# Four more places for raw weight blocks, and a new order of steps, in a one-layer hybrid encoder block

## What was changed

Four more places, of one block each, are open from the start: in the memory of `stage` (closed by the end of group `aq`, its first writer), `zraw` (closed by the fold of `gz`), `gate_b` (closed by the fold of `mgb`) and the scores `sc` with what follows them (closed by `values` or the first attention step, whichever comes first). As with the eight places in `kv_rest`, a block gets one only if it is done before the closing step, and the first writer waits for the last block that used it. `ORDER` and `INPUT` merge the same steps in another order, and which engine does some of the input's normalisation and affine, one convolution tap and one triangular matrix is changed (A is ScalarE, D is VectorE). The work itself is the same.

```diff
--- before.py
+++ after.py
@@ -53,11 +53,11 @@
 TAIL_OWN = P - OWN
 
 STATS_BY = "DDDA"
-XHAT_BY = "DDDA"
-
-TAP_BY = "AAADDAAAAAAAAAAA"
-TRI_BY = "DDDDDDDDDD"
-AFFINE_BY = ("AD", "AD", "AD", "DA")
+XHAT_BY = "ADDA"
+
+TAP_BY = "AADDDAAAAAAAAAAA"
+TRI_BY = "ADDDDDDDDD"
+AFFINE_BY = ("AD", "DA", "AD", "DA")
 
 
 B_BA = 0
@@ -89,7 +89,7 @@
 
 RAW = 6
 RING = 4
-MORE = {"early_k": 4, "early_v": 4, "h": 8, "kv": 2, "u": 1, "kdec": 1, "xd": 2, "att": 3, "work": 5, "whi": 1}
+MORE = {"h": 8, "kv": 2, "u": 1, "kdec": 1, "xd": 2, "att": 3, "work": 5, "whi": 1}
 
 C_IDENT, C_INCL, C_GT, C_ONES, C_PAIR, C_HALVES, C_LEVEL = range(7)
 META_LEVELS = META.bit_length() - 1
@@ -138,7 +138,7 @@
 
 
 
-INPUT = "s0 x0 t0z30 s1 a01 a00 x1 s2 t1 a10 a11 h1 h0 x2 s4 t2z1 a20z1 l1 a21z4 m0z2 w0 m1 h2 w1 l2 x4 t4 a40 h4 l4 s3 w2 x3 p00 l0 p01 t3 a31 a30 b0 h3 p10 l3 p11 c00 I w3 c10 C w4 b1"
+INPUT = "s0 s1 x0 t0z30 a01 a00 x1 s2 t1 a10 a11 h1 h0 x2 t2z1 s4 a20z1 l1 a21z4 m0z2 h2 w0 m1 l2 w1 x4 t4 a40 h4 l4 s3 l0 w2 x3 p00 p01 w3 t3 a31 a30 b0 h3 p10 p11 c00 C l3 I c10 w4 b1"
 INPUT_KINDS = {"s": "stats", "x": "xhat", "t": "turn", "a": "affine", "h": "hi", "l": "lo", "m": "metamix",
                "b": "bahalf", "p": "kvpart", "c": "kvhalf", "w": "split", "I": "inputs", "C": "consts"}
 
@@ -272,7 +272,7 @@
 
 
 
-ORDER = "m4 f2 m f m9 f5 m2 f m3 f m2 f m f m2 f m2 f3 m f m f m f m f m4 f2 m20 c m3 c2 m3 f c2 m c m f c3 m i f m2 c4 m4 c m3 f c4 m2 i m c f m2 i2 m f c i3 m i f m6 i f m c i3 m f c i c m c m c2 f c m c2 m i m f i c m c m c2 f m c i m i f i c m2 f i m2 c m c f i m2 c i c f m3 i m c2 i t f i2 m3 c f i m2 c m2 c f t c i c2 m i f c i c f t m i c m2 f i m f m t f m c i c m c2 m i c f m i3 f m2 i m2 f i f t c i f2 m c f2 i f i m i2 f m2 f c i f c i f3 c i f t i f2 i t m i f2 m3 f c m f i f2 i f2 c f2 m2 f i f c m c f2 m2 f t m i c i c f c m f2 m i2 t c i c m2 i c f3 m c f3 i t m c f m i c2 m i f t i m i m t c f c f2 i c2 f2 c f c f3 t f i3 t f5 i t2 m2 t m2 t m t m2 t f m i f3 m2 i m2 f m5 f m4 f3 m f3 m2 f6 m6 i f3 m f m2 f3 m2 f m f6 m2 f m3 f2 m f m f3 m f m f2 m f m f m f m f5 m2 f2 m f7 m f9 m f4 m2 f2 m f4 m f m4"
+ORDER = "m4 f m f m f m f m3 f m f m f2 m3 f m4 f3 m2 f m3 f m f2 m f m f2 m f m f2 m4 f m f m14 f m6 c2 m c m3 c m2 c2 m2 c3 m i m2 c5 m2 f m5 c3 m i c m2 f2 m2 f i2 f m i f i c m i m3 c m2 c f i c f m i m c i4 m2 c i c m c m c f c2 m i m c m c m f m c m f c2 i4 c m2 f m2 c m c m f i m2 c i m f m2 i c2 i c f t i c i m2 f m c i m3 c m t c i c2 m i c f i2 f t m2 i c m2 f i c m2 t c i f c m i f c2 m f m i f i m i m2 c m f i f5 t f m i2 m f m i m f i f c f2 t i f2 i f2 c i2 f t c m f i f m c m i m f2 c f i f3 c m i f2 c i m f m f i c m i c i t m f c f m c f i m i2 c f m f m t c m2 c f2 i f3 m c i c f2 m t c m i c2 m f2 i c t i m2 i t c f i f c f3 c2 f2 c f3 i3 t2 f5 t2 m2 t m2 t m t m2 t f m f3 m5 f m4 i m3 i m f3 m f3 m2 f6 i m4 f3 m2 f m3 f3 m2 f i f2 m f4 m2 f3 m4 f m f3 m f m f m f3 m2 f m f5 m2 f3 m f5 m f7 m2 f2 m f3 m3 f5 m f m f m f2"
 
 
 def plan():
@@ -344,6 +344,14 @@
 SPLIT_RANK = {b: n for n, b in enumerate(SPLIT)}
 
 
+
+
+EARLY_PLACES = {"early_k": (NCH - 1, ("silu", 0)), "early_v": (NCH - 1, ("silu", GH)),
+                "early_stage": (1, ("grpend", GROUP_AT["aq", 0])), "early_z": (1, ("fold", GROUP_AT["gz", 0])),
+                "early_gates": (1, ("fold", GROUP_AT["mgb", 0])),
+                "early_att": (1, min(("values",), ("att", 0, 0), key=PLACE.get))}
+
+
 def region_slots():
 
     frees = {("h", 0): ("kvhalf", NKV - 1, 1), ("whi", 0): ("kvhalf", NKV - 1, 1),
@@ -354,8 +362,10 @@
         frees["u", n] = ("delta", "p", n, 1)
         if n < LAST:
             frees["kdec", n] = ("delta", "t", n, 1)
-    regions, at = [("wst", 0, 0, RAW, -1), ("early_k", 0, RAW, NCH - 1, -1),
-                   ("early_v", 0, RAW + NCH - 1, NCH - 1, -1)], RAW + 2 * (NCH - 1)
+    regions, at = [("wst", 0, 0, RAW, -1)], RAW
+    for name, (more, _) in EARLY_PLACES.items():
+        regions.append((name, 0, at, more, -1))
+        at += more
     for (name, n), step in sorted(frees.items(), key=lambda item: PLACE[item[1]]):
         regions.append((name, n, at, MORE[name], PLACE[step]))
         at += MORE[name]
@@ -368,7 +378,8 @@
 def slots_of_blocks():
 
     free = {start + i: (freed, start + i) for _, _, start, more, freed in REGIONS for i in range(more)}
-    ends = {RAW + i: PLACE["silu", i // (NCH - 1) * GH] for i in range(2 * (NCH - 1))}
+    ends = {start + i: PLACE[EARLY_PLACES[name][1]] for name, _, start, more, _ in REGIONS if name in EARLY_PLACES
+            for i in range(more)}
     slot, before = {}, {}
     for b in WANTED:
         open_ = [s for s in free if s < RAW or b >= B_AKV and DONE_PLACE[b] < ends.get(s, len(STEPS))]
@@ -381,7 +392,7 @@
 
 SLOT, BEFORE = slots_of_blocks()
 EARLY = {name: max((DONE_RANK[b] for b in WANTED if start <= SLOT[b] < start + more), default=None)
-         for name, _, start, more, _ in REGIONS if name in ("early_k", "early_v")}
+         for name, _, start, more, _ in REGIONS if name in EARLY_PLACES}
 
 KV_START = {n: start for name, n, start, _, _ in REGIONS if name == "kv"}
 HOME = {s: s for s in range(SLOTS)} | {RAW + i: KV_START[i % (NCH - 1) + 1] + i // (NCH - 1) for i in range(2 * (NCH - 1))}
@@ -633,6 +644,8 @@
 
         early = {"early_k": slice(0, GH), "early_v": slice(GH, NKV)}
         raws = {"wst": wst, "h": more_h, "xd": more_xd, "att": more_att, "work": more_work}
+        for name, home in (("early_stage", "stage"), ("early_z", "zraw"), ("early_gates", "gate_b"), ("early_att", "sc")):
+            raws[name] = sb(name, [P, 1, D], place[home])
         over_whi = Region(place["whi"], place["hT"])
         rows_sb = over_whi("rows_sb", [P, NROWS - R_BOUT, GW])
         raws["whi"] = over_whi("more_whi", [P, MORE["whi"], D])
@@ -748,6 +761,11 @@
 
             eng.wait_ge(w_used, DONE_RANK[b] + 1)
 
+        def wait_early(eng, name):
+
+            if EARLY[name] is not None:
+                eng.wait_ge(w_used, EARLY[name] + 1)
+
         def wait_landed(eng, b):
             eng.wait_ge(w_landed[HOME[SLOT[b]]], 16 * LANDINGS[b])
 
@@ -941,7 +959,7 @@
                     sp.dma_start(srt[:], short.partition_broadcast(P)).then_inc(const_landed, 16)
                     sp.dma_start(cst[:, C_INCL:, :], consts[:, C_INCL:C_EIGHTHS, :]).then_inc(const_landed, 16)
                 name, n, _ = region_of(b)
-                if (name, n) not in open_ and name != "wst" and name not in early:
+                if (name, n) not in open_ and name != "wst" and name not in EARLY_PLACES:
                     if name in ("h", "whi"):
                         if not open_ & {("h", 0), ("whi", 0)}:
                             wait_used(sp, B_KV + NKV - 1)
@@ -1423,9 +1441,8 @@
                 nc.scalar.activation(hs[:], ps[:, bank, :], ACT.Copy).then_inc(taken[bank], 1)
 
             def silu_of_conv(j):
-                last = {0: EARLY["early_k"], GH: EARLY["early_v"]}.get(j)
-                if last is not None:
-                    act.wait_ge(w_used, last + 1)
+                if j in (0, GH):
+                    wait_early(act, "early_v" if j else "early_k")
                 act.wait_ge(conv_done, j + 1)
                 nc.scalar.activation(kv_meta[:, j, :], cacc[:, j % 2, 0:SQUARE], ACT.Silu)
                 nc.scalar.activation(kv_rest[:, :, j, :], cacc[:, j % 2, META:].rearrange("p (n t) -> p n t", t=P),
@@ -1557,6 +1574,8 @@
                     wait_filled(act, "fold", n - 2)
                 bank = use["acc", n][0]
                 wide = P * turned_tiles(n)
+                if name == "aq":
+                    wait_early(act, "early_stage")
                 nc.scalar.activation(stage[:, n % 2, 0:wide], ps[:, bank, 0:wide], ACT.Copy).then_inc(taken[bank], 1)
 
             def fold_result(n):
@@ -1576,6 +1595,7 @@
                     nc.scalar.activation(sgate[:, i % 2, 0:nt], gate_and_up(n, nt, 0), ACT.Silu).then_inc(sgate_ready, 1)
 
             def values():
+                wait_early(act, "early_att")
                 wait_filled(act, "values")
                 bank = use["values",][0]
                 src = ps[:, bank, :].rearrange("p (i t) -> p i t", t=P)
@@ -2034,6 +2054,8 @@
                 wait_filled(dve, *key)
                 if name in ("aq", "gz", "mgb", "mga"):
                     dst = {"aq": aqT, "gz": zraw, "mgb": gate_b, "mga": gate_a}[name]
+                    if name in ("gz", "mgb"):
+                        wait_early(dve, "early_z" if name == "gz" else "early_gates")
                     take(nc.vector.tensor_tensor(dst[:], fold_view(n), bias_of(n), ALU.add), *key)
                 elif name == "wa":
                     dve.wait_ge(gate_tanh, 2)
@@ -2056,6 +2078,8 @@
                     wait_filled(dve, "scores", a)
                     if a:
                         dve.wait_ge(prob_raw, a)
+                    else:
+                        wait_early(dve, "early_att")
```

## The program it belongs to

```python
def _chunked_gated_delta_rule(q, k, v, beta, log_a):
    b, lp, h, dk = q.shape
    dv = v.shape[-1]
    nc = lp // CHUNK

    def to_chunks(t):
        t = t.reshape((b, nc, CHUNK, h) + t.shape[3:])
        return jnp.moveaxis(t, 3, 1)

    qc, kc, vc = to_chunks(q), to_chunks(k), to_chunks(v)
    bc = to_chunks(beta)
    g = jnp.cumsum(to_chunks(log_a), axis=-1)
    idx = jnp.arange(CHUNK)
    incl = idx[:, None] >= idx[None, :]
    strict = idx[:, None] > idx[None, :]
    decay = jnp.exp(jnp.where(incl, g[..., :, None] - g[..., None, :], -jnp.inf))
    kb = kc * bc[..., None]
    lmat = jnp.where(strict, jnp.einsum('bhnid,bhnjd->bhnij', kb, kc) * decay, 0.0)
    amat = lmat + jnp.eye(CHUNK, dtype=jnp.float32)
    rhs = jnp.concatenate([vc * bc[..., None], kb * jnp.exp(g)[..., None]], axis=-1)
    sol = lax.linalg.triangular_solve(amat, rhs, left_side=True, lower=True, unit_diagonal=True)
    u, w = sol[..., :dv], sol[..., dv:]
    aqk = jnp.einsum('bhnid,bhnjd->bhnij', qc, kc) * decay
    q_dec = qc * jnp.exp(g)[..., None]
    k_dec = kc * jnp.exp(g[..., -1:] - g)[..., None]
    g_last = jnp.exp(g[..., -1])

    def step(s, xs):
        q_i, k_i, u_i, w_i, a_i, gl = xs
        v_new = u_i - jnp.einsum('bhcd,bhde->bhce', w_i, s)
        o = jnp.einsum('bhcd,bhde->bhce', q_i, s) + jnp.einsum('bhij,bhje->bhie', a_i, v_new)
        s = s * gl[..., None, None] + jnp.einsum('bhcd,bhce->bhde', k_i, v_new)
        return s, o

    xs = tuple(jnp.moveaxis(t, 2, 0) for t in (q_dec, k_dec, u, w, aqk, g_last))
    s0 = jnp.zeros((b, h, dk, dv), jnp.float32)
    _, o = lax.scan(step, s0, xs)
    o = jnp.moveaxis(jnp.moveaxis(o, 0, 2), 1, 3)
    return o.reshape(b, lp, h, dv)
...
def _token_mixer(h, valid, w_in, b_in, sinks, conv_w, a_log, dt_bias, norm_g, w_branch_a, w_branch_b, w_out, b_out):
    b, lp, _ = h.shape
    proj = h @ w_in + b_in
    aq, ak, av, gq, gk, gv, gz, gb, ga, mga, mgb = jnp.split(proj, SPLIT_IDX, axis=-1)
    ya = _sliding_window_sink_attention(
        aq.reshape(b, lp, A_HEADS, A_HEAD_DIM), ak.reshape(b, lp, A_KV_HEADS, A_HEAD_DIM),
        av.reshape(b, lp, A_KV_HEADS, A_HEAD_DIM), sinks)
    yb = _gated_deltanet(gq, gk, gv, gz, gb, ga, conv_w, a_log, dt_bias, norm_g, valid)
    merged = jax.nn.sigmoid(mga) * (ya @ w_branch_a) + jax.nn.sigmoid(mgb) * (yb @ w_branch_b)
    return merged @ w_out + b_out

def _swiglu_ffn(h, w_ffn_in, w_ffn_out):
    gate, up = jnp.split(h @ w_ffn_in, [FFN_HIDDEN], axis=-1)
    return (jax.nn.silu(gate) * up) @ w_ffn_out
...
def reference(x, meta, ln_in_g, ln_in_b, w_in, b_in, attn_sinks, conv_w, a_log, dt_bias, gdn_norm_g,
              w_branch_a, w_branch_b, w_out, b_out, ln1_g, ln1_b, w_ffn_in, w_ffn_out, ln2_g, ln2_b):
    b = x.shape[0]
    lp = x.shape[1] + CHUNK
    lead = jnp.zeros((b, LEAD_PAD, D_MODEL), x.dtype)
    metas = jnp.broadcast_to(meta.astype(x.dtype)[None], (b, N_META, D_MODEL))
    h = jnp.concatenate([lead, metas, x], axis=1)
    valid = jnp.arange(lp) >= LEAD_PAD
    h = _layernorm(h, ln_in_g, ln_in_b)
    for l in range(DEPTH):
        mix = _token_mixer(h, valid, w_in[l], b_in[l], attn_sinks[l], conv_w[l], a_log[l], dt_bias[l],
                           gdn_norm_g[l], w_branch_a[l], w_branch_b[l], w_out[l], b_out[l])
        h = _layernorm(ALPHA * h + mix, ln1_g[l], ln1_b[l])
        h = _layernorm(ALPHA * h + _swiglu_ffn(h, w_ffn_in[l], w_ffn_out[l]), ln2_g[l], ln2_b[l])
    return h[:, CHUNK:]
```

## Where the time went without the edit

| | before |
|---|---|
| median of 3 timed runs | 402.26 us (401.64 to 404.18) |
| profiled execution: its own time | 401.23 us |
| profiled execution: span of the slowest core | 399.4 us |
| spans of the 8 cores | 396.6 to 399.4 us |
| PE (TensorE matmul) busy | 369.5 us, 93% |
| DVE (VectorE) busy | 207.8 us, 52% |
| ACT (ScalarE) busy | 165.0 us, 41% |
| weights and inputs read | 83.42 MB, 210 GB/s over the span |
| chain that ended last, by engine | PE 69%, DVE 20%, DMA 3%, ACT 3%, issue 2% |

### Profiler output for the unedited kernel

One profiled execution on the slowest core, in us unless ns is written; L12 is line 12 of the kernel. 1 busy time (PEld: TensorE's weight loads), 2 busy tenths in 40 slices (PEclk: granted clock), 3 DMA queues, 4 the chain that ended last, 5 costly groups with the idle time before them and its releaser, 6 DMA issues.

```text
span 399.4 us, 7259 instructions; the slowest of 8 cores (396.6 to 399.4 us)
## 1 busy us (share of the span) xinstructions
PE 369.5 (93%) x2829; PEld 281.1 (70%) x2829; DVE 207.8 (52%) x454; ACT 165.0 (41%) x425; POOL 25.1 (6%) x34
## 2 busy tenths in 40 slices
PE   6679999999999879997999999999994999999993
PEld 6669998779999879996999566654452573333661
DVE  3875659455877999999345335354047140000003
ACT  1457598769686312234455436644110002101100
POOL 0112000240303000000000000010002000000000
PEclk9658999999999978999599999999996899999997
DMA  6951321611211322319998899998999999999970
GB/s 180 312 181 44 112 103 53 159 53 54 63 69 46 117 79 98 115 60 237 292 322 241 279 315 342 338 323 264 323 332 339 334 314 325 331 343 319 327 261 27
DMA packets 24481, 84.16 MB, mean 211 GB/s; under 512 B 2816, under 2 KB 3712, under 8 KB 24448
## 3 DMA queue, kind: packets, MB, share of 16 engines
q1 hardware_dynamic: 24288, 83.57, 65.3%
q10 hardware_dynamic: 160, 0.13, 0.1%
HBM read 83.42 MB, written 0.26 MB: 210 GB/s over the span
## 4 chain that ended last, share of the span: by engine, by line
PE 69%; DVE 20%; DMA 3%; ACT 3%; issue 2%; SPq 1%; POOL 0%; DVEq 0%; ACTq 0%
PE ps L1051 28%; PE ps L971 12%; PE ps L1231 10%; DVE cacc L1843 4%; DMA wst<-in_wstream 3%; DVE lane_x L2007 3%; PE ps L1016 3%; DVE lane_tmp L2004 2%; PE ps L1210 2%; PE ps L1166 2%; DVE lane_n L1995 2%; PE ps L1064 2%; PE ps L1256 1%; PE ps L1101 1%; PE ps L1253 1%
## 5 line engine op out<-in xcount | busy, mean ns | idle before, releaser
L971 PE MATMUL ps<-hT,whi 128*128 128x264 f32 x512 | 102.1, 297 | 0.9 <-issue 0.9
L971 PEld LDWEIGHTS ps<-hT,whi 128*128 128x128 f32 x512 | 81.5, 194 | 2.3 <-issue 1.9
L971 PE MATMUL ps<-hT,low_wst 128*128 128x264 f32 x256 | 74.0, 289 | 0.0
L971 PEld LDWEIGHTS ps<-hT,low_wst 128*128 128x128 f32 x256 | 49.4, 193 | 0.0
L1843 DVE SCALAR_TENSOR_TENSOR cacc<-cbuf,col,cacc 128x528 f32<-128x528 f32 x48 | 37.6, 785 | 6.8 <-ACT cacc L1452 5.4
L1016 PE MATMUL ps<-tail,wst 128*128 128x68 f32 (+1 forms) x176 | 31.5, 313 | 7.9 <-DMA wst<-in_wstream 4.7
L1016 PEld LDWEIGHTS ps<-tail,wst 128*128 128x128 f32 x176 | 28.3, 225 | 8.9 <-issue 8.5
L1560 ACT ACTIVATE stage<-ps 128x512 f32<-128x512 f32 (+1 forms) x13 | 7.1, 546 | 55.2 <-PE ps L1051 55.2
L1818 DVE TENSOR_TENSOR low_wst<-wst,whi 128x1024 fp32r<-128x1024 f32 x16 | 19.6, 1225 | 13.9 <-ACT whi L1380 13.7
L2050 DVE TENSOR_TENSOR hid<-sgate,ps 128x256 f32<-128x256 f32 (+1 forms) x6 | 2.4, 400 | 42.8 <-ACT sgate L1576 42.8
L1445 ACT ACTIVATE cbuf<-ps,col 128x264 f32<-128x264 f32 x28 | 13.4, 478 | 25.0 <-PE ps L971 24.9
(11 more groups left out here) (337 smaller groups left out, 666.2 us busy)
## 6 DMA issues: line engine op xcount, KB each, us to landing
wst<-in_wstream SPq DMA_DIRECT2D x50, 512.0 KB, 6.2
more_h<-in_wstream SPq DMA_DIRECT2D x32, 512.0 KB, 12.2
more_kv<-in_wstream SPq DMA_DIRECT2D x24, 512.0 KB, 12.3
more_u<-in_wstream SPq DMA_DIRECT2D x11, 512.0 KB, 14.3
more_work<-in_wstream SPq DMA_DIRECT2D x10, 512.0 KB, 15.4
more_kdec<-in_wstream SPq DMA_DIRECT2D x9, 512.0 KB, 11.5
more_att<-in_wstream SPq DMA_DIRECT2D x6, 512.0 KB, 14.4
more_whi<-in_wstream SPq DMA_DIRECT2D x4, 512.0 KB, 14.1
```

Of the source, the lines that this page charges most:

```text
L971: mm = nc.tensor.matmul(dst, w, v[:, k, at:at + n], start=start and m == 0, stop=stop and m == 2)
```

## A guess before measuring

The prediction took waits for free places to bind the loads up to about 180 us, then DMA and TensorE together, with TensorE deciding the end. 3.7 + 1 = 4.7 us off 402.26 gave 397.6 us, range 391.5 to 404 us.

## Timing with the edit

The edit saved 0.71% of the run time.

| | before | after |
|---|---|---|
| median | 402.26 us | 399.67 us |
| ratio after / before, 95% interval | | 0.9929 (0.9913 to 0.9946) |
| profiled execution: its own time | 401.23 us | 398.04 us |
| span of the slowest core | 399.4 us | 396.1 us |
| TensorE busy | 369.5 us | 364.9 us |

The change takes 0.7% off, 2.9 us by the ratio. Measured a second time, on another occasion, the same kernel had a ratio of 0.9912 (0.9879 to 0.9945). In some executions of every kernel the cores of a die show a lower granted clock and the time is some per cent longer; the ratios leave these out.

The account below looks back on a forecast made before the run.

Parts of the forecast that it names:

- both limits are close from 180 us on: Behind 180 us: DMA share near 1 and TensorE busy almost without a break, so both are close to their limits.
- TensorE is busy almost without a break from 180 us to its last run: From 180 us TensorE was said to work nearly without pause until its last group matmuls end at 392.3 us.
- TensorE gains only if blocks are loaded and used earlier: Behind 180 us, DMA and TensorE were both said to gain only from weight blocks loaded and used earlier; no separate size.
- four blocks, 6.4 us of transfer, come out of the saturated stretch: New places all full at 180 us: four blocks at about 325 GB/s take 6.4 us of transfer from the saturated stretch.
- four blocks used earlier, in the idle time under the lane steps, 3.7 us: TensorE idle at 140 to 160 and 180 to 190 us takes four blocks earlier, 0.93 us each: 3.7 us off.
- a fuller TensorE keeps 1 us of the clock behind the lane steps: Behind the idle time, a clock of 0.51 for 10 us costs up to 4.9 us; 1 us counted as kept.
- The early weight wait, counted as nothing: Early 4.7 us wait for a weight block may go, but the input then meets the next limit; nothing counted.

## Looking back

### Why the prediction was right in the outcome and partly wrong in its reasons

The forecast was 397.6 us (391.5 to 404), 1.2% faster; measured were 399.67 us and a ratio of 0.9929, 0.7% faster. The direction and the range held, the gain was forecast at 4.7 us and is 2.9 us.

**The main cause.** TensorE got ahead by the new order of steps, and not by the places. Before, the last steps of the recurrence stood behind nearly all of the filler work. TensorE then had nothing left while VectorE and GpSimd finished the recurrence's output: it was idle for 5.3 us at 300 to 305 us on all eight cores, and at 305 to 310 us the granted clock was 0.50 to 0.57 on all of them. After, these steps stand ahead of the last fillers, the idle time is 2.8 us, and the feed-forward starts at 323.4 us instead of 329.5 us (medians of eight cores). The new order with the old places has the same start, 323.1 us; the four places with the old order have 330.3 us. With only the last 27 steps of the order changed, the start is 325.4 us, so two thirds of the lead are made there.

**What arrives in the time.** Timed beside each other, the four places alone had a ratio of 0.999 (0.9975 to 1.0005), the last 27 steps alone 0.9978 (0.9958 to 0.9998), the whole new order with the old places 0.9964 (0.9942 to 0.9985), and the whole change 0.9912 (0.9879 to 0.9945). So the new order by itself shows less than half of the gain of that occasion, and the rest was there only with places and order together; the intervals leave its size open.

**Why only 2.9 of some 6 to 8 us arrive.** The unbroken feed-forward takes 61.2 us. Before the change it was unbroken on every core. On the slowest core after it begins 8.3 us earlier, but the last weight block lands at 387.8 us, and the end moves by 3.3 us only. With half of the last weight matrix left unloaded, the changed kernel has its unbroken 61.2 us again, and the median span falls from 395.3 to 390.8 us, of which 1.0 us is an earlier start. So the limit has changed hands at the end: first TensorE, now the stream of weights, at 326 GB/s and a DMA share of 0.99 from 300 to 385 us. The stream was close already: before, it ran at 327 GB/s in that stretch, and its last weights came at 388.6 us in the median, some 2 us before TensorE ended. "Perfetto Trace Analysis" of the Trainium skill, section "Engine Utilization", gives 358 GB/s as the share of one core when both cores of a pair read; the trace of the changed kernel comes to 91% of that from 300 to 385 us, and to no more on any core.

**The step "both limits are close from 180 us on": right.** TensorE came last before the change on all eight cores, and the loads come last after it on all eight (seven of eight in a second trace).

**The step "TensorE is busy almost without a break from 180 us to its last run": wrong at one place.** TensorE's wait for `vtok`, the outputs of the recurrence, was 5.8 us before the change, the longest of its waits, longer than the weight wait that the prediction named. It lay at 300 us, and it was where most of the lead could be had. The prediction held that TensorE gains only if blocks are loaded and used earlier; here it gained by other work put under a wait.

**The step "four blocks, 6.4 us of transfer, come out of the saturated stretch": right at 180 us, wrong behind it.** With the places alone, core 7 had 119 x 180 us of weights by then instead of 107 x 180 us, 2.2 MB or four blocks. But from 180 to 300 us it then read 259, 297 and 305 GB/s in the three parts instead of 271, 319 and 311. On the mean of the cores, all of the 1.9 MB was given back by 300 us (all but 0.2 MB of 2.1 in a first trace). The step took the stretch behind 180 us for one with a fixed rate, in which bytes already there are time saved. By the plan, the stream still waits for places there, and the four new ones close at 230 to 280 us: the plan has four more blocks ahead at the start of the lane steps, one more at the end of chunk 3, none at the feed-forward.

**The step "four blocks used earlier, in the idle time under the lane steps, 3.7 us": wrong.** No blocks are used earlier there. When the lane steps end, the old plan has used 10 raw blocks and the new one 10 and one eighth. TensorE's idle time at 140 to 160 us did fall, from 2.8 to 1.1 us on the slowest core, by other spacing of the same work. The lead from everything up to 220 us is 1.7 us there; the rest of the 8.3 us is made behind it, in steps that the prediction did not price.

**The step "a fuller TensorE keeps 1 us of the clock behind the lane steps": wrong in its place.** The mean granted clock at 190 to 200 us rose from 0.53 to 0.66 (medians of eight cores; 0.60 in a second trace), but at 180 to 190 us it fell from 1.00 to 0.83, and from 180 to 220 us the median is 0.87 in both kernels. What came back lay elsewhere. At 140 to 160 us the median rose from 0.83 to 0.91, 1.6 us of full clock. At 290 to 320 us it rose from 0.89 to 0.97 (0.94 in the second trace), 1.5 to 2.4 us, behind the shorter wait for `vtok`. "Perfetto Trace Analysis" of the Trainium skill, section "Matmul Optimizations", says that the matmul engine scales its power with use and that matmuls should run back to back in batches. The trace agrees in part: the clock was low behind the idle 5.3 us on all eight cores, but behind the idle 2.8 us of the changed kernel it was low on four and stayed at 1.00 on the other four.

**The early weight wait, counted as nothing: not contradicted.** It is 3.6 us after and 4.7 us before on the slowest cores, 3.0 and 3.5 us in the median; no run changed it alone.

**Luck.** Neither term of the forecast, 3.7 us for the blocks and 1 us for the clock, came about in the way it was told. That 2.9 us of gain lie as near as they do to the 4.7 us of the forecast is luck.

**Open.** How much the places are worth beside the new order: the order alone had 0.9964 (0.9942 to 0.9985), the whole change 0.9912 (0.9879 to 0.9945) beside it and 0.9929 (0.9913 to 0.9946) the first time. It would fit that places count only once the stream is last. But at 300 us the whole change was only 0.3 MB ahead of the order alone, 0.9 us of transfer at 326 GB/s, on the mean of the cores, which is less than the 2 us between the times, and two traces of the places alone differ by as much. Also open is which of the earlier steps of the new order make the other 2 us of lead; they were tried only together, with `INPUT` and the division between engines.

### What to carry to other kernels

Before pricing a buffer that is meant to bring work forward, list the longest waits of the engine that ends last, and see what each engine's list of steps has left to do under them. Here the steps around one wait of 5.8 us made 4.1 us of lead, and four buffers alone made none. A buffer that closes before the stretch that is limited gives its lead back; count how far ahead the plan lets the loads be at several points, the last included. And when one limit is moved, look how far behind it the next one stands: here the stream of weights let 3.3 of the 8.3 us gained on TensorE arrive, and before the change its last weights had come only some 2 us ahead of TensorE's end.

### What the runs showed of the hardware that was not expected

With 119 instead of 107 GB/s up to 180 us, the same stream of weights ran at 297 instead of 319 GB/s at 220 to 260 us on the same core number, while the DMA share shown was 0.96 against 0.99. Over the eight cores the mean rate there fell from 319 to 297 GB/s, by 7%, and the mean share from 0.98 to 0.94, by 4%; the first trace has 301 GB/s and 0.94. So the share alone shows little more than half of the fall.

Behind 5.3 us without work TensorE's granted clock was at its lower level on all eight cores. Behind 2.8 us it was there on four cores of the changed kernel and at the full level on four; in a second trace five cores had the lower level and three had not.
